# Recurrence gates: one stationary matrix per 64-channel block, high part and remainder of u stacked on the partitions

**Profiler page.** One profiled execution on the slowest core, in us unless ns is written; L12 is line 12 of the kernel. 1 busy time (PEld: TensorE's weight loads), 2 busy tenths in 40 slices (PEclk: granted clock), 3 DMA queues, 4 the chain that ended last, 5 costly groups with the idle time before them and its releaser, 6 DMA issues.

```text
span 1700.4 us, 21246 instructions
## 1 busy us (share of the span) xinstructions
PE 1670.2 (98%) x7484; PEld 1364.1 (80%) x7484; DVE 880.7 (52%) x1165; ACT 643.4 (38%) x825; POOL 818.7 (48%) x604
## 2 busy tenths in 40 slices
PE   8999999999999999999999999999999999999997
PEld 5687877878878888888888888888888888888886
DVE  6688887555356434344557676743333432232234
ACT  6534333444233111121345757563333432222222
POOL 3446245635325544444436656564444444444443
PEclk9999999999999999999999999999999999999998
DMA  5123212233113222333223333323232233222323
GB/s 212 62 75 106 81 63 87 99 135 101 62 62 100 97 91 96 99 99 99 91 94 101 122 99 111 111 99 99 99 97 90 98 99 99 92 94 99 99 99 99
DMA packets 48784, 166.51 MB, mean 98 GB/s; under 512 B 5270, under 2 KB 7446, under 8 KB 48475
## 3 DMA queue, kind: packets, MB, share of 16 engines
q1 hardware_dynamic: 44864, 158.51, 28.1%
q10 hardware_dynamic: 3866, 7.28, 1.2%
HBM read 163.66 MB, written 2.11 MB: 97 GB/s over the span
## 4 chain that ended last, share of the span: by engine, by line
PE 38%; issue 25%; POOL 20%; DVE 2%; POOLq 0%; DMA 0%; ACT 0%; DVEq 0%; SPq 0%
POOL m_w_lo L545 19%; PE ps L625 13%; PE ps L627 12%; PE ps L626 12%; POOL m_QL L586 0%; DVE m_h L2521 0%; DVE m_cbuf L1967 0%; DMA m_raw<-in_strips 0%; POOLq L562 0%; DVE m_cbuf L1973 0%; PE ps L820 0%; POOLq L560 0%; DVE m_cbuf L1975 0%; DVE ps L2107 0%; DVE m_ctmp L1965 0%
## 5 line engine op out<-in xcount | busy, mean ns | idle before, releaser
L545 POOL TENSOR_TENSOR m_w_lo<-m_raw,m_w_hi 128x512 fp32r<-128x512 f32 x582 | 786.7, 1374 | 827.7 <-ACT m_w_hi L1219 827.5
L1219 ACT ACTIVATE m_w_hi<-m_raw 128x1024 fp32r<-128x1024 f32 x291 | 307.0, 1057 | 628.1 <-DMA m_raw<-in_strips 627.9
L625 PE MATMUL ps<-m_XH,m_w_hi 128*128 128x512 f32 x1096 | 437.5, 399 | 3.6 <-POOL m_w_lo L545 3.0
L627 PE MATMUL ps<-m_XH,m_w_lo 128*128 128x512 f32 x1096 | 427.0, 390 | 0.0
L626 PE MATMUL ps<-m_XL,m_w_hi 128*128 128x512 f32 x1000 | 389.4, 389 | 0.0
L625 PEld LDWEIGHTS ps<-m_XH,m_w_hi 128*128 128x128 f32 x1096 | 205.9, 188 | 53.0 <-POOL m_w_lo L545 6.1
L627 PEld LDWEIGHTS ps<-m_XH,m_w_lo 128*128 128x128 f32 x1096 | 205.7, 188 | 43.2
L626 PEld LDWEIGHTS ps<-m_XL,m_w_hi 128*128 128x128 f32 x1000 | 187.9, 188 | 40.8 <-issue 2.4
L625 PE MATMUL ps<-m_FH,m_w_hi 128*128 128x512 f32 (+1 forms) x438 | 169.3, 387 | 0.4 <-DVE m_FL L1752 0.4
L627 PE MATMUL ps<-m_FH,m_w_lo 128*128 128x512 f32 (+1 forms) x438 | 169.1, 386 | 0.0
L626 PE MATMUL ps<-m_FL,m_w_hi 128*128 128x512 f32 (+1 forms) x438 | 169.1, 386 | 0.0
(11 more groups left out here) (397 smaller groups left out, 2201.9 us busy)
## 6 DMA issues: line engine op xcount, KB each, us to landing
m_raw<-in_strips SPq DMA_DIRECT2D x294, 512.0 KB, 3.3
m_x_in<-in_x SPq DMA_DIRECT2D x4, 512.0 KB, 8.3
m_spread<-g_kept ACTq DMA_DIRECT2D x8, 256.0 KB, 3.3
m_x_res<-in_x ACTq DMA_DIRECT2D x1, 2048.0 KB, 9.2
m_memf<-in_mem SPq DMA_DIRECT2D x1, 1024.0 KB, 15.6
m_decay<-in_decay ACTq DMA_DIRECT2D x1, 1024.0 KB, 10.3
out<-m_h SPq DMA_DIRECT2D x8, 128.0 KB, 1.8
out<-m_h ACTq DMA_DIRECT2D x8, 128.0 KB, 1.8
```

Of the source, the lines that this page charges most:

```text
L545: nc.gpsimd.tensor_tensor(w_lo[:, c], raw[:, c], f(w_hi[:, c]), ALU.subtract).then_inc(lo_ready, 1)
L625: pe.matmul(dst, hi[:, c], xh, start=first, stop=False)
L627: return pe.matmul(dst, lo[:, c], xh, start=False, stop=last)
L1219: act.activation(w_hi[:, c], raw[:, c], ACT.Copy).then_inc(hi_ready, 1)
```

**Old kernel.**

| what | us |
|---|---|
| median of 3 runs (lowest, highest) | 1702.3 (1701.36, 1704.37) |
| the profiled execution, its own time | 1702.18 |
| its span, first to last instruction | 1700.4 |
| TensorE matmul busy, share of the span | 1670.2, 98% |
| VectorE busy | 880.7, 52% |
| GpSimd busy | 818.7, 48% |
| ScalarE busy | 643.4, 38% |
| mean granted TensorE clock | 0.997 |

**Computes.**

```python
u_b = causal_depthwise_conv(x_b, conv_b_w[l], conv_b_b[l])
...
xh = xf.reshape(Bsz, S, LRU_HEADS, LRU_HEAD_DIM)
r = jax.nn.sigmoid(jnp.einsum('bshd,hde->bshe', xh, w_a.astype(f32)).reshape(Bsz, S, W) + b_a.astype(f32))
i = jax.nn.sigmoid(jnp.einsum('bshd,hde->bshe', xh, w_x.astype(f32)).reshape(Bsz, S, W) + b_x.astype(f32))
log_a = -LRU_C * r * jax.nn.softplus(-lam.astype(f32))
a = jnp.exp(log_a)
b = jnp.sqrt(-jnp.expm1(2.0 * log_a)) * (i * xf)
```

**Change tried.** The gate strip is laid out anew: for each of the two heads b of the tile, 128 columns that hold w_a of this head in the first 64 and w_x in the other 64, and this 64 x 128 matrix stands twice, on partitions 0 to 63 and on 64 to 127. The activation is stored to fit: `uS[b]` holds the rounded part of head b's 64 channels on the head's own 64 partitions and the remainder on the other 64. One matmul over 128 partitions then gives hi x (uh + ul), so each head takes two matmuls (hi and lo), four a turn in place of six. As the PSUM bank 5 + b now holds gate r of head b on partitions 0 to 63 and gate i on 64 to 127, the sigmoids go in four parts of 64 partitions. The rounded copy and the remainder are made in two parts each, and the lows of the gate strip cover 2 x 128 columns in place of 2 x 512.

```diff
-        uH = at("uH", T, 160 * KB, F32R)
-        uL = at("uL", T, 162 * KB, F32R)
+        uS = [at("uS0", T, 160 * KB, F32R), at("uS1", T, 162 * KB, F32R)]
...
+            def gates_low(slot):
+
+                for block in range(2):
+                    c = slice(slot * STRIP + block * P, slot * STRIP + (block + 1) * P)
+                    nc.gpsimd.tensor_tensor(w_lo[:, c], raw[:, c], f(w_hi[:, c]), ALU.subtract).then_inc(lo_ready, 1)
...
-            lows(S_HY + 18, N_STRIPS)
+            lows(S_HY + 18, S_IN)
+            with pool.Fori(0, KT // 2) as i:
+                for u in range(12):
+                    pool.wait_ge(hi_ready, i * 12 + (S_IN + u + 1))
+                    if u % 6 < 5:
+                        low((S_IN + u) % RING)
+                    else:
+                        gates_low((S_IN + u) % RING)
+            lows(S_MG, N_STRIPS)
...
-                    pe.wait_ge(u_pair, mt + 1)
+                    pe.wait_ge(u_pair, mt * 2 + 2)
                     if not first:
-                        pe.wait_ge(gates_free, mt)
-                    for g in range(2):
-                        mm = three(ps[:, 5 + g, :], (S_IN + n) % RING, g, uH[:], uL[:], True, True)
+                        pe.wait_ge(gates_free, mt * 2)
+                    for block in range(2):
+                        c = slice((S_IN + n) % RING * STRIP + block * P, (S_IN + n) % RING * STRIP + (block + 1) * P)
+                        pe.matmul(ps[:, 5 + block, :], w_hi[:, c], uS[block][:], start=True, stop=False)
+                        mm = pe.matmul(ps[:, 5 + block, :], w_lo[:, c], uS[block][:], start=False, stop=True)
                     mm.then_inc(pe_done, 1)
...
-                act.activation(uH[:], t2[1][:], ACT.Copy).then_inc(u_high, 1)
+                for block in range(2):
+                    r = slice(block * 64, (block + 1) * 64)
+                    act.activation(uS[block][r, :], t2[1][r, :], ACT.Copy).then_inc(u_high, 1)
...
-                act.activation(t2[6][:], ps[:, 5, :], ACT.Sigmoid, bias=col("ba", mt)).then_inc(achain, 1)
-                act.activation(t2[7][:], ps[:, 6, :], ACT.Sigmoid, bias=col("bx", mt)).then_inc(gates_free, 1)
+                for gate, name in ((6, "ba"), (7, "bx")):
+                    for block in range(2):
+                        r, q = slice(block * 64, (block + 1) * 64), slice((gate - 6) * 64, (gate - 5) * 64)
+                        act.activation(t2[gate][r, :], ps[q, 5 + block, :], ACT.Sigmoid,
+                                       bias=const[r, COL[name] + mt:COL[name] + mt + 1]
+                                       ).then_inc(gates_free if gate == 7 else achain, 1)
                 ahead(n + 5)
-                act.wait_ge(gates_free, mt + 1)
+                act.wait_ge(gates_free, 2 * mt + 2)
...
-                dve.wait_ge(u_high, mt + 1)
-                dve.tensor_tensor(uL[:], t2[1][:], f(uH[:]), ALU.subtract).then_inc(u_pair, 1)
+                dve.wait_ge(u_high, 2 * mt + 2)
+                for block in range(2):
+                    r, q = slice(block * 64, (block + 1) * 64), slice((1 - block) * 64, (2 - block) * 64)
+                    dve.tensor_tensor(uS[block][q, :], t2[1][r, :], f(uS[block][r, :]), ALU.subtract
+                                      ).then_inc(u_pair, 1)
...
-                dve.wait_ge(gates_free, mt + 1)
+                dve.wait_ge(gates_free, 2 * mt + 2)
...
-                lru[b * 64:(b + 1) * 64, g * P + b * 64:g * P + (b + 1) * 64] = w[2 * m + b]
+                for side in range(2):
+                    lru[side * 64:(side + 1) * 64, b * P + g * 64:b * P + (g + 1) * 64] = w[2 * m + b]
```

**Outcome.** New time over old: 1.0089, so slower.

The changed kernel takes 1718.86 us (median of 5 runs, 1717.05 to 1720.89), the kernel before 1702.68 (median of 5, 1701.36 to 1704.87). The ratio is 1.0089, with a 95% interval of 1.0078 to 1.0100: slower by about 16 us. The forecast was 1718.5. The profiled execution took 1719.39 us, its span 1717.6.

The account below looks back on a forecast made before the run. A VectorE-ScalarE chain of 28.9 us a turn was taken to pace TensorE. Terms of +2.09 us a turn over seven turns, +0.37 in the first and +1.35 at the fourth merge strip gave +16.4: 1718.5 us, range 1709 to 1724.

Parts of the forecast that it names:

- the ring: In the recurrence loop, VectorE and ScalarE hand one chain back and forth once per turn, 28.9 us, pacing TensorE.
- Part 1: TensorE's gate matmuls: two of 126 fewer per turn, 3.6 us in all, booked as no gain.
- Part 2: ScalarE's gate sigmoids: four over 64 partitions, 2.88 us in place of 1.16, +1.72 us a turn.
- Part 3: ScalarE's rounded copy of the activation: a second copy that VectorE waits for, +0.66 us a turn.
- part 4: VectorE's remainder: two subtractions, 1.42 us in place of 0.86, +0.56 us a turn.
- Part 5: GpSimd's gate-strip lows: shorter halves let VectorE's contended x convolution step end earlier, -0.85 us a turn.
- The fourth merge strip: Its lows stand behind the last turn's sigmoids on ScalarE; 0.37 us of cover meets +1.72, so TensorE waits +1.35 us.
- The first turn: Only the copy, remainder and lows changes lie ahead of the lows of strip n+6: +0.37 us.
- (a): Operations on half the partitions overlap as whole tiles do: 1.27 us a turn, +9.8 us, 1712.0 us; chance 0.25.
- (b): GpSimd's shorter gate lows give VectorE nothing: 6.8 us more, 1725.3 us; chance 0.10.
- (c): TensorE is the bound in the loop, so 16 matmuls fall out: 1698.6 us, faster; chance 0.04.
- (d): Operations on half the partitions cost half the time: total stays within 3 us of 1702; chance 0.05.

Follow-up runs that it names:

- e1: The kernel before with only the gate strip's lows shortened from 2 x 512 to 2 x 128 columns: 1699.48 us, ratio 0.9974 to the kernel before.
- e9: e1 with two useless matmuls a turn added, 128 a turn: 1703.92 us, ratio 0.9999 to the kernel before.
- e5: The changed kernel with the two matmuls a turn put back as useless work: 1719.28 us, ratio 1.0093 to the kernel before.
- e2: The kernel before with only the two sigmoids split into four over 64 partitions each: 1716.92 us, ratio 1.0078 to the kernel before.
- e4: The kernel before with only uH and uL each written by two operations over 64 partitions: 1712.33 us, ratio 1.0050 to the kernel before.
- e3: e2 with the four sigmoids reordered, both gates on partitions 0 to 63, then both on 64 to 127: 1715.45 us, ratio 1.0066 to the kernel before.
- e6: The changed kernel with the gate strip's lows covering 2 x 512 columns again: 1725.77 us, ratio 1.0127 to the kernel before.
- e10: The changed kernel with ScalarE's copy for strip n+9 moved from ahead of Sqrt to behind Gelu: 1713.31 us, ratio 1.0055 to the kernel before.
- e7: The changed kernel with ScalarE's copy for strip n+6 moved ahead of its wait for u: 1727.34 us, ratio 1.0134 to the kernel before.

**Why the prediction was right, and where it was not.**

Point by point, in the order of the prediction:

- **What bounds the kernel.** Right: e1 and e9 show that the kernel before was paced by the ring, with TensorE 0.3 us a turn behind it, and e5 that matmuls are free once the ring is longer.
- **Part 1, no gain from 16 matmuls.** Right (e5).
- **Part 2, +1.72 a turn.** 1128.44 - 1125.60 = 2.84 against 1.16: +1.68; e2 alone +1.70.
- **Part 3, +0.66, and part 4, +0.56.** The two copies take 1.28 us, and `uS` to `pA` 1117.96 - 1116.53 = 1.43, against 0.63 and 0.86: +0.65 and +0.57. Both together in e4: +1.25. That the result is written on other partitions than it is read from cost nothing that can be seen: 1.41 us in the change as in e4, where it isn't.
  The Trainium skill, "VectorE: DVE Perf Modes", section "Two Vector instructions with no wait between them", has a VectorE instruction that changes its first quadrant of partitions start only when all earlier ones have finished; the two subtractions, 0.69 us long and 1.41 together, agree.
  ScalarE shows the same wait in e2 and e3. The Trainium skill, "ScalarE: Activation LUTs", section "What ACT_TABLE_LOAD costs", says that activations one behind the other overlap by about 93 ns; here an overlap of 0.10 to 0.12 us was met only where the first partition stays, in the old pair of sigmoids and in two of the starts of e3.
- **Part 5, -0.85.** The two steps take 1.62 in place of 2.45, -0.83; e6 gives 0.85. But one term in it was mis-sized: I had 0.41 us for a half of 128 columns, and the two halves stand at 1.80 us together, 0.90 each. In e1, in a turn where VectorE came 0.36 us late, they stand at 1.38, the first of them at 0.50. GpSimd's row has its waits for VectorE in it, before the change as well as after. The relief came out right because it hangs on when the first half ends: this half takes 1.76 us before and 0.93 after, 0.83 less, and the third step ends 0.55 us behind it both times. The prediction took both lengths without these waits, and they fell out of the difference.
- **The sum.** 2.09 a turn was expected, 30.94 - 28.85 = 2.09 measured. Seven turns: 14.6 expected, 216.64 - 203.10 = 13.5 measured. The step that missed is that I took all seven turns of before for equal: in its profile turn 6 is 1.0 us longer than the others, and the changed kernel's has no such turn. In it VectorE starts the first convolution step 0.36 us late (no row shows why), and the two steps behind it then both meet GpSimd and take 3.36 us in place of 2.45:

```profile
1069.53 3.36 DVE L2379 SCALAR_TENSOR_TENSOR m_t<-m_pX,m_const,m_t 128x512 f32<-128x512 f32 x2
```

- **The fourth merge strip, +1.35.** From the seam to it 1141.95 - 1123.93 = 18.02 us against 16.47 before: +1.55.
- **The first turn, +0.37,** is in a difference of 907.29 - 906.04 = 1.25 us at the first seam, of which some 0.85 is there before the loop begins, in code that the change doesn't touch. Behind the fourth merge strip another 0.86 us is lost (575.65 against 574.79 to the end of the span). Such differences come and go in the other profiles too, and ahead of the loop they are larger than 1 us: turn 0 starts its `pX` at 891.71 us in e5 and at 895.94 in e10. I leave their cause open. The spans differ by 1.25 + 13.54 + 1.55 + 0.86 = 17.2 us, the medians by 16.2; the forecast of +16.4 owes part of its closeness to misses that cancel. In the spans, the seven turns were forecast 1.1 us too long, the fourth merge strip came 0.2 us later than forecast, and some 1.7 us lie where nothing was forecast.
- **No cost of the clock.** Wrong as a step, right in the sum. In two of the eight turns the granted clock fell after TensorE's idle time at the seam. The stretch that the prediction went by had 1.8 us of idle time, once; the seams have up to 2.6, once per turn (2.8 was forecast). By stretch, kernel after (columns as in the earlier trace rows), behind the seams of turns 1 and 5:

```profile
938.30:941.80 3.50, 3.48 (x8) 0.51 0.23 90
1061.90:1065.40 3.50, 3.32 (x14) 1.00 0.29 112
```

At 0.51, the 1.2 GHz level, matmuls follow one another every 0.43 us. The idle time ahead was 2.58 us in the turn where the clock fell and 2.51 where it didn't (2.53 in the other turn where it fell, 2.54 in another where it didn't), so its length alone doesn't tell them apart. The loss of 1.6 us is paid out of the next seam: TensorE waits 0.94 us there in place of 2.5. As long as the ring is the pace, it costs nothing.
- **The rivals.** (a), halves that overlap, is refuted by e2 (1.0078, interval from 1.0065, where it gives 1.0053), and its condition shown by e3. (b), no relief by the short lows, by e1 and e6. (c), TensorE as the pace, by e5, and by e1, where the gain came without a matmul removed. (d), half the partitions for half the price, by e2 and e4.

**What to carry to other kernels.**

An engine busy 98% of the time may still be paced by a ring of other engines that is just as long: look at one seam of the loop, ask which wait ends last, and follow it back until it closes, before a matmul is given a price. What half the partitions save in a matmul is paid on the engines that feed and read it, since an operation on 64 partitions takes the time of one on 128. And when an operation is moved, look at what it will run beside: two moves that ought to have been free cost 0.44 and 0.65 us a turn by meeting VectorE.

**What the runs showed of the hardware.**

- An activation or a VectorE operation on 64 partitions and 512 columns takes as long as on 128 (0.64 and 0.70 us). Behind one that begins on another partition, an activation starts about 0.13 us later than it otherwise would (e2, e3); a change of the partition written is enough (the changed kernel).
- GpSimd's subtraction and VectorE's operations on two SBUF inputs hold each other up: the same convolution steps take 2.45 or 1.62 us, and the two halves of `uS` 1.41 or 2.38, by what GpSimd runs (e6, e7). A VectorE operation with one SBUF input is held up too: the rounded copy into `BH` takes 1.40 us in the changed kernel and 0.43 in e10.
- The Trainium skill, "SBUF — State Buffer", section "Who interferes with whom", says that a VectorE instruction with two SBUF inputs contends with a GpSimd instruction that reads SBUF, and that the port pair they share is an exclusive lock. The rows of the third convolution step agree: it ends 0.55 us behind GpSimd's first half, whether this half is 1.76 us long or 0.93.
- The granted clock fell to the lower level behind some idle times of 2.5 us of TensorE and not behind others of the same length.
